# Hybrid decoder step on eight cores: value sums of the sample attention by halving additions, earlier in the order, and the final norm from a compact tile

**Profiler page.** One profiled execution on the slowest core, in us unless ns is written; L12 is line 12 of the kernel. 1 busy time (PEld: TensorE's weight loads), 2 busy tenths in 40 slices (PEclk: granted clock), 3 DMA queues, 4 the chain that ended last, 5 costly groups with the idle time before them and its releaser, 6 DMA issues.

```text
span 764.2 us, 13171 instructions; the slowest of 8 cores (756.0 to 764.2 us)
## 1 busy us (share of the span) xinstructions
PE 714.3 (93%) x5523; PEld 685.9 (90%) x5523; DVE 351.8 (46%) x875; ACT 254.4 (33%) x552; POOL 87.4 (11%) x79
## 2 busy tenths in 40 slices
PE   3989999999899999897899999999999979999993
PEld 2789999999799998676799999999999879999993
DVE  1753250749884796777633221211177942222111
ACT  3731222135784737767322000000121642000001
POOL 1063342023120000000000440000000000000000
PEclk9989999999999996999999999999999999999998
DMA  8812514151000352021669974469987108855402
GB/s 262 296 59 73 196 42 154 42 181 57 29 1 0 111 156 88 1 111 36 244 235 312 340 267 178 182 224 326 330 307 224 22 30 306 291 183 198 152 1 29
DMA packets 15452, 119.86 MB, mean 157 GB/s; under 512 B 1772, under 2 KB 4080, under 8 KB 8608
## 3 DMA queue, kind: packets, MB, share of 16 engines
q1 hardware_dynamic: 13712, 107.47, 42.2%
q0 software_dynamic: 1680, 11.54, 4.4%
HBM read 117.24 MB, written 2.67 MB: 157 GB/s over the span
## 4 chain that ended last, share of the span: by engine, by line
PE 47%; DVE 6%; ACT 1%; issue 0%; DVEq 0%
PE bank L597 27%; PE bank L893 11%; DVE xn_room L1778 3%; PE bank L925 2%; PE bank L632 2%; PE bank L647 1%; PE bank L873 1%; PE bank L596 1%; PE bank L866 0%; DVE state L1616 0%; DVE head_room L1535 0%; PE bank L735 0%; PE bank L917 0%; PE bank L913 0%; DVE ring L1605 0%
## 5 line engine op out<-in xcount | busy, mean ns | idle before, releaser
L597 PE MATMUL bank<-xn_room,big 128*128 128x160 f32 (+1 forms) x800 | 103.0, 288 | 0.0
L597 PEld LDWEIGHTS bank<-xn_room,big 128*128 128x128 f32 x800 | 101.1, 191 | 0.0
L1741 DVE TENSOR_TENSOR xn_room<-bank,xn_room 128x160 f32<-128x160 f32 (+1 forms) x44 | 13.6, 309 | 124.5 <-PE bank L597 113.1
L1834 POOL TENSOR_TENSOR wl<-ring,wh 128x1040 fp32r<-128x1040 f32 x17 | 52.5, 3090 | 127.6 <-ACT wh L955 127.5
L1258 ACT ACTIVATE xn_room<-xn_room 128x160 f32<-128x160 f32 (+1 forms) x44 | 14.3, 325 | 145.5 <-DVE xn_room L1741 145.5
L619 PE MATMUL bank<-xh,wh 128*128 128x384 f32 (+2 forms) x320 | 60.9, 334 | 0.0
L619 PE MATMUL bank<-xh,wl 128*128 128x384 f32 (+2 forms) x320 | 56.3, 319 | 3.6 <-POOL wl L1834 3.6
L597 PE MATMUL bank<-xn_room,ring 128*128 128x160 f32 (+1 forms) x432 | 56.5, 288 | 0.0
L619 PEld LDWEIGHTS bank<-xh,wh 128*128 128x128 f32 x320 | 52.4, 196 | 4.4 <-issue 3.7
L619 PE MATMUL bank<-xl,wh 128*128 128x384 f32 (+2 forms) x320 | 56.0, 318 | 0.0
L597 PEld LDWEIGHTS bank<-xn_room,ring 128*128 128x128 f32 x432 | 54.9, 191 | 0.0
(11 more groups left out here) (409 smaller groups left out, 1217.1 us busy)
## 6 DMA issues: line engine op xcount, KB each, us to landing
big<-in_w_gu SPq DMA_DIRECT2D x13, 2048.0 KB, 10.5
ring<-in_w_in SPq DMA_DIRECT2D x28, 520.0 KB, 4.3
big<-in_w_dn SPq DMA_DIRECT2D x8, 1408.0 KB, 6.9
ring<-in_w_gu SPq DMA_DIRECT2D x5, 2048.0 KB, 11.3
gdn_room<-in_w_gu SPq DMA_DIRECT2D x4, 2048.0 KB, 9.8
ring<-in_w_dn SPq DMA_DIRECT2D x4, 1408.0 KB, 6.9
gdn_room<-in_w_dn SPq DMA_DIRECT2D x4, 1408.0 KB, 7.2
ring<-in_w_pw SPq DMA_DIRECT2D x2, 2048.0 KB, 10.7
```

The source lines that it names most:

```text
L597: mm = pe.matmul(out[0][:, u * E:u * E + E - c0], w[:, 2 * (j % 2) + u, k, :], xf[:, k, c0:E], start=(k == 0), stop=(k == KD - 1))
L1741: dve.tensor_tensor(g, b[:, 0:E - c0], r, ALU.mult).then_inc(gate_scaled, 1)
L1834: pool.tensor_tensor(wl[:, s, :], w_raw[:, s, :], wh[:, s, :].bitcast(F32), ALU.subtract).then_inc(wl_done, 1)
```

**Old kernel.**

- median of 3 runs: 766.88 us (765.89 to 766.93)
- the profiled execution's own time: 765.96 us
- its span on the slowest core, core 3: 764.2 us (756.0 to 764.2 us over the cores)
- TensorE matmul, busy: 714.3 us (93%)
- VectorE, busy: 351.8 us (46%)
- ScalarE, busy: 254.4 us (33%)
- mean granted TensorE clock, core 3: 0.971
- the two stores of y, from issue to landing: median 6.8 us, 258 KB each
- the second load of values, issued at 147.73 us, to landing: 11.1 us

**Reference program.**

```python
def rms_norm(x, w, eps=RMS_EPS):
    xf = x.astype(jnp.float32)
    y = xf * lax.rsqrt(jnp.mean(xf * xf, axis=-1, keepdims=True) + eps)
    return (y * w.astype(jnp.float32)).astype(x.dtype)

def diff_attn_core(q, k, v, q_pos, k_pos, lam, rel_bias):
    ...
    p = jax.nn.softmax(s, axis=-1)
    a = p[:, :, 0] - lam * p[:, :, 1]
    return jnp.einsum('bhqk,bkhe->bqhe', a.astype(v.dtype), v)

def reference(...):
    # layer 0
    #   h = rms_norm(x) @ W_in; x += [diff_attn(h_A) ; gated_deltanet(h_B)] @ W_out
    #   x += swiglu(rms_norm(x))
    # layer 1
    #   x += conformer_conv(rms_norm(x)); x += swiglu(rms_norm(x))
    y_prompt = rms_norm(xp, norm_final)
    y_sample = rms_norm(xs, norm_final)
```

**Modification.** The weighted values of the sample attention are summed by three additions that halve the number of rows, in place, where one strided reduction did it. The second value sum moves from behind the first convolution of the keys to right behind `vas`, ahead of it. For the final norm, each residual add of the last layer is followed by a multiplication of x with the norm's weight into a compact tile `y_out` (129 columns a channel block); after the inverse root has been computed, two multiplications of half the tile each apply it, and the stores read that tile. The sum of squares is made of two matmuls: one over the sum of the first seven blocks, one over the last block's square alone. ScalarE's function table for the logarithm is loaded ahead of the first square of the last layer and not behind the last one.

```diff
--- before.py
+++ after.py
@@ -180,8 +180,8 @@
     for pair in range(H // 2):
         for b in range(NB + 1):
             s += [("va", pair, b)] + between.get((pair, b), [])
-    between = {(0, 0): [("vas",)], (0, 1): [("gates",)], (0, 2): [("gatefn",)], (1, 2): [("gsum",)], (2, 2): [("sav",), ("sout",)], (3, 0): [("cx",)], (3, 2): [("ct",)]}
-    after = {0: [("sv", 1)], 2: [("bands",)]}
+    between = {(0, 0): [("vas",), ("sv", 1)], (0, 1): [("gates",)], (0, 2): [("gatefn",)], (1, 2): [("gsum",)], (2, 2): [("sav",), ("sout",)], (3, 0): [("cx",)], (3, 2): [("ct",)]}
+    after = {2: [("bands",)]}
     for q in range(2 * H):
         for ch in range(3) if q < H else (1, 2):
             s += [(("kb", "vb")[q // H], q % H, ch)] + between.get((q, ch), [])
@@ -382,6 +382,7 @@
         X0 = KD * W - KD * E
         x = room(xn_room, X0, KD, E)
         assert FREE + 4 * E <= X0 and NB * H * E + 2 * T > FREE
+        y_out = room(side, 0, KD, OWN + 1)
         AFTER_HIST = 3 * KD * E + KD * (OWN + 1) + 8 + KD * (CW - 1)
         s_prodh, s_sum = room(xn_room, AFTER_HIST, KD, CW - 1), room(xn_room, AFTER_HIST + KD * (CW - 1), KD)
         assert AFTER_HIST + KD * CW <= FREE
@@ -564,8 +565,8 @@
                 sp.dma_start(slot(s)[:, 0:size], a[what][part]).then_inc(w_in[s], 16)
             for half in range(2):
                 ks = slice(half * KD // 2, (half + 1) * KD // 2)
-                sp.wait_ge(n_out, 3 * KD + ks.stop)
-                sp.dma_start(o["y"][:, ks, :], xf[:, ks, HALO:E]).then_inc(y_stored, 16)
+                sp.wait_ge(n_out, 4 * KD + half + 1)
+                sp.dma_start(o["y"][:, ks, :], y_out[:, ks, :]).then_inc(y_stored, 16)
             sp.wait_ge(y_stored, 16 * 2)
 
 
@@ -875,7 +876,10 @@
                     i = args[0]
                     c0 = NORM_C0[i]
                     pe.wait_ge(n_summed, i + 1)
-                    mm = pe.matmul(b[:, 0:E - c0], ones[:, :], xsq[:, 0, c0:E], start=True, stop=True)
+                    mm = pe.matmul(b[:, 0:E - c0], ones[:, :], xsq[:, 0, c0:E], start=True, stop=(i < 3))
+                    if i == 3:
+                        pe.wait_ge(n_squared, 4 * KD)
+                        mm = pe.matmul(b[:, 0:E - c0], ones[:, :], xsq[:, KD - 1, c0:E], start=False, stop=True)
                 elif kind == "gu":
                     layer, j = args
                     use(f"w_gu{layer}", j // 2)
@@ -1242,11 +1246,14 @@
                     wait_evicted(act, *st)
                     if n == 0 and i:
                         act.wait_ge(n_rstd, i)
+                    if i == 3 and n == 0:
+                        act.preload_act_table_set(LN_EXP)
                     act.activation(xsq[:, n, c0:E], x[:, n, c0:E], ACT.Square).then_inc(n_squared, 1)
                 elif kind == "fs":
                     i = args[0]
                     c0 = NORM_C0[i]
-                    act.preload_act_table_set(LN_EXP)
+                    if i < 3:
+                        act.preload_act_table_set(LN_EXP)
                     wait_full(act, *st)
                     act.activation(rstd[:, c0:E], b_of(*st)[:, 0:E - c0], ACT.Ln, scale=1.0 / D, bias=1e-6).then_inc(ev(*st), 1)
                     wait_evicted(act, *st)
@@ -1320,7 +1327,8 @@
 
                 c0 = NORM_C0[i]
                 wait_evicted(dve, *job)
-                dve.tensor_scalar(xf[:, n, c0:E], x[:, n, c0:E], vcol(NORM_V[i], n), None, ALU.mult).then_inc(n_out, 1)
+                out = y_out[:, n, :] if i == 3 else xf[:, n, c0:E]
+                dve.tensor_scalar(out, x[:, n, c0:E], vcol(NORM_V[i], n), None, ALU.mult).then_inc(n_out, 1)
 
             dve.wait_ge(vec_in, 16)
             for st in STEPS:
@@ -1470,7 +1478,10 @@
                     v = page_room.rearrange("p (y e) -> p y e", e=P)
                     weight = s_w[:, SUB * half:SUB * (half + 1), :].rearrange("p r h -> p (r h)")
                     step(dve.tensor_tensor(v, v, weight.unsqueeze(2).to_broadcast([P, SUB * H, P]), ALU.mult))
-                    dve.tensor_reduce(s_acc[half], page_room.rearrange("p (r x) -> p x r", r=SUB), AX.X, ALU.add).then_inc(page_read, 1)
+                    y = page_room.rearrange("p (r x) -> p r x", r=SUB)
+                    for n in (SUB // 2, SUB // 4):
+                        step(dve.tensor_tensor(y[:, 0:n, :], y[:, 0:n, :], y[:, n:2 * n, :], ALU.add))
+                    dve.tensor_tensor(s_acc[half], y[:, 0, :], y[:, 1, :], ALU.add).then_inc(page_read, 1)
                     if half:
                         dve.wait_ge(page_read, 4)
                         dve.tensor_tensor(s_acc[0], s_acc[0], s_acc[1], ALU.add).then_inc(v_summed, 1)
@@ -1720,18 +1731,18 @@
                     d = x[:, n, c0:E]
                     dve.tensor_tensor(d, d, b_of(*st)[:, 0:E - c0], ALU.add).then_inc(ev(*st), 1)
                     i = 0 if kind == "wo" else 1 + 2 * args[0]
-                    if i < 3:
-                        norm_weight(i, n, st)
-                    if n >= 2:
+                    if i == 3 and n == KD - 1:
+                        add_square(i, n - 1).then_inc(n_summed, 1)
+                    norm_weight(i, n, st)
+                    if 2 <= n < KD - (i == 3):
                         step(add_square(i, n - 1))
                 elif kind == "norm":
                     i = args[0]
-                    c0 = NORM_C0[i]
+                    dve.wait_ge(n_out, 4 * KD)
                     dve.wait_ge(n_rstd, i + 1)
-                    for n in range(KD):
-                        wait_evicted(dve, *NORM_SRC[i], n)
-                    for k in range(KD):
-                        dve.scalar_tensor_tensor(xf[:, k, c0:E], x[:, k, c0:E], vcol(NORM_V[i], k), rstd[:, c0:E], ALU.mult, ALU.mult).then_inc(n_out, 1)
+                    for half in range(2):
+                        d = y_out[:, half * KD // 2:(half + 1) * KD // 2, :]
+                        dve.tensor_tensor(d, d, rstd[:, HALO:E].unsqueeze(1).to_broadcast([P, KD // 2, OWN + 1]), ALU.mult).then_inc(n_out, 1)
                 elif kind == "gev":
                     layer, j = args
                     c0 = (0, HALO)[layer]
@@ -1815,7 +1826,8 @@
                     if n >= 2:
                         step(add_square(2, n - 1))
                 elif kind == "fs":
-                    add_square(args[0], KD - 1).then_inc(n_summed, 1)
+                    if args[0] < 3:
+                        add_square(args[0], KD - 1).then_inc(n_summed, 1)
 
 
         @blk.gpsimd
```

**Forecast.** TensorE was taken to set the pace at the key norm sums, with a serial chain at the end. Savings of 3.9 + 0.7 + 1.0 + 0.8 = 6.4 us gave about 760.5 us; predicted 760.8 us, 8 in 10 between 758.3 and 763.6.

**Outcome.** New time over old: 0.9898, so faster.

| | before | after |
|---|---|---|
| median of 4 runs | 766.38 us (765.5 to 766.93) | 758.25 us (756.24 to 761.03) |
| ratio, with its 95% interval | | 0.9898 [0.9864, 0.9931] |
| the profiled execution's span, slowest core | 764.2 us (core 3) | 756.5 us (core 6) |
| spans over the cores | 756.0 to 764.2 us | 748.8 to 756.5 us |
| TensorE busy | 714.3 us (93%) | 716.7 us (95%) |

The kernel became faster by 1.0%, about 8 us.

What follows compares the result with a forecast made beforehand.

Steps and rivals of the forecast that it cites:

- The late square: Key norm sum, around 174 to 198 us: TensorE's idle time (2.2 us) and low clock behind it (1.7 us) go, saving 3.9 us.
- Why the square comes in time: Second value sum: additions take 3.9 us for 7.49, ahead of the first convolution, where VectorE idles while values come in.
- The additions at 3.9 us: Second value sum on VectorE: additions of 2048, 1024 and 512 elements take about 3.9 us in place of 7.49.
- Table load, split sum and two multiplications: Final norm: 1.28 us load leaves, 0.46 us matmul enters, saving 0.7 us; multiplies replacing eight scalings save 1.0 us.
- The store: Last store of y, 6.8 us to land in 516-byte pieces: rows four times as long save 0.8 us, unpriced estimate.
- Nothing counted as given back in the recurrence: Recurrence: some of the gain could come back as waits there; no size subtracted, likeliest case a little above the sum.
- The strongest way to the other side: First norm sum: value sum waits for its page, gates and convolution slip, wait and low clock return, costing 6 us: 770 us.

**Why the prediction was right, and what it mis-sized.**

**The main cause of the outcome.** Two stretches on the path that sets the end became shorter, in every core. The end of the kernel, from the last residual add on, went from 12.3 to 6.1 us in the median of the cores, of which 4.7 us (between the two slowest cores) come from the two stores of y alone: they read rows of 2,064 bytes and no longer pieces of 516, and land after 2.1 to 2.4 us where it was 5.1 to 7.4. The stretch of the key norm sums (from the first to the last sum over the squared DeltaNet keys) went from 43.5 to 39.7 us, because TensorE no longer waits about 2 us for a late square and no lower clock follows the wait. More cores than before spent some 3 us more in the recurrence behind it, five in place of two. Together the kernel takes 758.25 us where it took 766.38.

**The forecast as a whole.** It was 760.8 us, 758.3 to 763.6; the measured median of 758.25 us lies 0.05 us below that range, and the measured ratio of 0.9898 on the 766.88 us that the forecast started from gives 759.1 us, inside it. Direction and main mechanisms were right. The terms, one by one:

- *The late square, 3.9 us (2.2 of idle time, 1.7 of lower clock): right in sum, not in its parts.* The stretch shrank by 3.8 us on the median core. With the value sums changed alone it was 39.6 or 39.7 us on every core, and the kernel gained 0.54% [0.14%, 0.94%], some 3 to 4 us. A lower clock is part of it: before, the granted clock behind the idle time was 0.58 over 4 us, part of it at 1.2 GHz; after, it is 1.00 in that place. But it is worth less than 1.7 us. On one core of the kernel before the clock stayed at 1.00 behind a wait of 2.1 us, and that core took 42.3 us where the seven others took 43.4 to 43.8. Beyond the wait itself it lost 0.5 us to the 39.7 us of after, the others 1.8 or 1.9; so the lower clock cost 1.3 to 1.4 us. Another 0.5 us or so comes with such a wait at full clock, as it also did with the additions alone; what it is was not looked for, and the forecast had no term for it. The norm sum of that one core (core 5) with its wait, and the two stretches of 4 us around it:

```profile
187.86 1.96 PE L730 MATMUL bank<-side,ones 128*128 128x512 f32 x4 [2.06 <-ACT side L1042]
...
186.00:190.00 4.00, 2.14 (x6) 1.21 (x7) 3.90 (x12) 3.85 (x8) 0.15 (x1) 1.00 0.00 0
190.00:194.00 4.00, 4.00 (x24) 4.00 (x24) 3.96 (x2) 3.91 (x6) 2.28 (x1) 1.00 0.00 0
```

- *Why the square comes in time: half right.* The prediction let the additions save 3.6 us and the new place use idle time, without asking whether one alone would do. Neither does. The additions alone leave a wait of 0.8 or 0.9 us (41.0 us from first to last norm sum); the new place alone puts a wait of 0.9 to 4.1 us in front of the first norm sum. The first sum that ends early brings the second page of values early (asked for 33.0 us ahead of the first norm sum on the slowest core after, 29.7 us before), and the second sum itself is 1.1 us shorter; with both it has room ahead of the first convolution. Which of these two gains would do alone was not tried.
- *The additions at 3.9 us: mis-sized.* The first value sum took 3.55 + 0.69 = 4.2 us, near the estimate, which was scaled from the multiplication's 4.42 us. The second took 5.66 + 0.69 = 6.35 us, because GpSimd subtracts weights at the same time. The starts and ends fit turns taken whole: that subtraction began at 156.46 us, 0.2 us behind the first addition, and took 4.34 us where 2.44 us is its length alone; the first two additions together grew by 2.1 us. On the slowest cores the strided reduction took 7.49 to 7.55 us with and without GpSimd at work. So the second sum became 1.1 us shorter, not 3.6. The Trainium skill, "SBUF — State Buffer", section "Who interferes with whom", has this: an operation of VectorE with two inputs in SBUF shares a port with GpSimd's reads, a reduction does not. The traces agree, with 5.66 us against 3.55 for the additions and no such growth for the reduction.
- *Table load, split sum and two multiplications, 0.7 + 1.0 = 1.7 us: nearly right, 1.4 us.* From the start of the last square to the logarithm it is 751.63 - 750.59 = 1.04 us after and was 753.78 - 752.16 = 1.62 us before, 0.6 us less. The two multiplications took 1.30 us in all, with the 2.20 us of the scalings before them 0.9 us less; the hand-over ahead of them grew by less than 0.1.
- *The store, 0.8 us: the term that was most wrong.* It was called an estimate that no row prices, and it was 4.7 us in the pair of profiles. With the compact tile alone the last stretch was 7.35 us in place of 12.3; with the changed kernel's tile spread out again it was 10.55 in place of 6.1. The size varies with the execution, though: over the 40 cores of the five traces with 516-byte pieces landing took 3.9 to 8.3 us, over the 24 cores of the three traces with long rows 2.1 to 2.4. So the store is worth 1.5 to 6.2 us, and 0.8 is outside all of it. The packets point the same way: on the slowest core before, 1,056 of them kept the 16 DMA engines busy for 18.4% of a window of 29.2 us, 5.4 us; the 288 of the kernel after did so for 1.4 us. The busy time varies too, though: on core 0 of the kernel before it was 2.2 us, and landing took 5.1.
- *Nothing counted as given back in the recurrence, beyond a likeliest case "a little above" the sum: too hopeful by the traces; whether the change has a part in it stays open.* From the last norm sum to the first residual add two cores of eight took 178.1 and 178.7 us before, and five of eight took 177.6 to 179.5 us after; the others took 175.4 to 176.0. The windows of two cores of the kernel before, each at the same distances behind its last norm sum (core 0, 175.8 us in all, then core 4, 178.7 us):

```profile
313.60:323.60 10.00, 7.79 (x69) 6.04 (x67) 7.75 (x30) 5.93 (x15) 0.00 (x0) 1.00 0.01 2
363.60:373.60 10.00, 9.59 (x60) 8.00 (x59) 6.07 (x25) 4.14 (x11) 0.00 (x0) 0.83 0.80 238
```

```profile
313.70:323.70 10.00, 8.17 (x63) 6.91 (x64) 6.65 (x27) 5.17 (x13) 0.00 (x0) 0.83 0.00 0
363.70:373.70 10.00, 10.00 (x62) 9.21 (x61) 5.51 (x21) 4.13 (x11) 0.00 (x0) 0.72 0.78 262
```

  The same instructions run under two patterns of the granted clock. Both cores are at 0.61 to 0.71 from 70 to 90 us behind the last norm sum; then they part, first by a dip to 0.83 at 100 us on the longer one. Added up over 180 us, the granted clock falls short of full by 10.2 us on core 0 and by 13.6 us on core 4. With only the final norm changed, and so with this part of the kernel untouched, four cores of eight took the longer pattern, so it does not need the change. But over all traces 7 of 24 cores with the old value sums took it (177.6 us or more), and 21 of 40 with the additions or the new place, which is too few to say whether the change makes it more frequent. What picks the pattern was not found. In the pair of profiles it cost the slowest core 3.3 us, which the store's surplus of 3.9 us more than paid for. The forecast's closeness rests in part on these two errors.

**The strongest way to the other side** was that the gates and the first convolution slip behind the first norm sum. In the kernel after it did not come: the gates were copied at 163.25 us, ScalarE idled 1.06 us for them, and the first norm sum began without a wait. With the place changed but the slow reduction kept, it did come: ScalarE idled 9.17 us for the gates on the slowest core, the first norm sum waited on every core, and a lower clock followed on three of eight. It was a real danger, and the additions are what kept it away.

**What stays open.** Why 516-byte pieces land in 3.9 us on one core and in 8.3 us on another was not tried, nor what picks the clock pattern of the recurrence.

**What to carry to other kernels.**

Read the last store like any other link of the chain: take its landing time from the DMA view, count its packets, and lay the tile so that each partition gives one long row. Before a step is moved into an idle stretch, ask what it must wait for there: here the earlier place was worth nothing until the step before it had also become shorter. And price an operation of VectorE with two inputs in SBUF by a row that ran beside the same neighbour on GpSimd.

**What the runs showed of the hardware.**

- The stores' pieces were 516 bytes, and rows four times as long landed in 2.1 to 2.4 us in place of 3.9 to 8.3 us, for the same 258 KB each. The Trainium skill, "DMA: Bandwidth & Descriptors", section "Specifications", has 512 bytes as the least transfer for line rate; here 516 bytes were far from what 2,064 gave, and the measurement decides.
- Two additions of 2,048 and 1,024 elements took 3.55 us with GpSimd idle, and 5.64 to 5.82 us beside its subtraction; the reduction over the same page took 7.4 to 7.6 us in both cases.
- A lower clock behind a wait of TensorE comes or does not come. In the kernel before, behind waits of 1.9 to 2.3 us, it came on seven cores, whose stretch of the norm sums was longer than after by the wait and another 1.8 or 1.9 us; on the eighth the granted clock stayed at 1.00 behind a wait of 2.1 us, and the stretch was longer by the wait and 0.5 us. With the additions alone, behind waits of 0.8 or 0.9 us, it stayed at 1.00 on all eight cores, and the stretch was longer by the wait and 0.4 to 0.6 us. With the new place alone it stayed at 1.00 behind waits of 0.9 to 1.5 us on five cores and fell behind waits of 2.4, 3.2 and 4.1 us on the other three.
